# Band probabilities in the bias tile, and two weight slots released by the global heads

### Which function is being tuned?

```python
u = rmsnorm(h, attn_norm_g)
qa, ka, va, qb, kb, vb = split(u @ w_in)
oa = global_axial_attention(qa, ka, va, ...)      # 8 heads, 2 kv heads, all 512 keys, rotary
ob = window_sink_attention(qb, kb, vb, bias, sink)  # 8 heads, 2 kv heads, |i-j| <= 128, band of 384 keys
#   s = qb . kb * scale + bias, masked; softmax over the band and one sink logit; times vb
h = h + concat([oa, ob]) @ w_out
h = h + square(relu(rmsnorm(h) @ w_up)) @ w_down
h = h + sigmoid(rmsnorm(h) @ w_gate) * rmsnorm(p @ w_ple)
out = rmsnorm(h)
```

### Which lines change?

The band's scores with bias, their exponentials and the normalised probabilities are written over the bias tile instead of into `probs`. The band's transposed probabilities go into two new tiles, `pt_band`, that lie over the global keys and values (`kat`, `va`). `probs` and `pt` then belong to the global heads alone, and slots 18 and 19 are given out for units 38 and 39, behind the second `pv_done` (both global products with the values), instead of for units 51 and 52 behind unit 32. The units behind move to other slots: unit 40, for one, waits for unit 24 instead of 26. GpSimd's addition of the validity row waits for the first `pv_done` and is four operations of 384 columns instead of one of 1536. The transfers of two gain vectors move from ahead of unit 50 to ahead of unit 52.

```diff
--- before.py
+++ after.py
@@ -68,6 +68,7 @@
 
 OUT_EARLY = 4
 ATTENTION_DONE = U_OUT + 8
+GLOBAL_DONE = U_KVB + 2.75
 
 
 def turn_of(u):
@@ -76,14 +77,14 @@
 
 
 def allocate():
-    last = {n: -2 for n in NEAR} | {n: U_KVB + min(n - LATE[0], 3) for n in LATE} | {n: ATTENTION_DONE for n in LAST}
+    last = {n: -2 for n in NEAR} | {n: U_KVB + min(n - LATE[0], 3) for n in LATE} | {n: GLOBAL_DONE for n in LAST}
     fills = dict.fromkeys(last, 0)
     slot, fill, before = {}, {}, {}
     for b in range(XB):
         last[b], fills[b] = 5 * b + 0.5, int(b > 0)
     for u in range(UNITS):
         n = min((n for n in last if last[n] < u), key=lambda n: (turn_of(last[n]), n))
-        before[u] = None if last[n] == -2 else ("x", n) if last[n] % 1 else ("u", last[n])
+        before[u] = None if last[n] == -2 else ("pv", 0) if last[n] == GLOBAL_DONE else ("x", n) if last[n] % 1 else ("u", last[n])
         fills[n] += u > 0
         slot[u], fill[u], last[n] = n, 16 * fills[n], u
     return slot, fill, before
@@ -170,14 +171,16 @@
         gate = sb("gate", [P, FOLD], f32)
         final_gain = sb("final_gain", [P, FOLD], f32)
         qt = sb("qt", [P, 2, HEADS * TOK], f32, at=at)
+        pt_at = list(at)
         kat = sb("kat", [P, KVH, SEQ], f32, at=at)
         va = sb("va", [P, TT, KW], f32, at=at)
+        pt_band = [sb(f"pt_band{r}", [P, BT, 2, P], f32, at=pt_at) for r in range(2)]
         bias_at = list(at)
         bias = sb("bias", [P, HEADS // 2, BAND], f32, at=at)
         onehot = sb("onehot", [BUCKETS, PITCH], f32, at=bias_at)
         mask_row = sb("mask_row", [HEADS, PITCH], f32, at=bias_at)
         bias_rows = sb("bias_rows", [HEADS, PITCH], f32, at=bias_at)
-        assert at[0] <= place[0] and bias_at[0] <= at[0]
+        assert at[0] <= place[0] and bias_at[0] <= at[0] and pt_at[0] <= at[0]
 
 
         at = list(place)
@@ -277,6 +280,9 @@
         def rows(s):
             return slice(s * TOK, (s + 1) * TOK)
 
+        def probs_t(r):
+            return pt[r] if 2 * r < NA else pt_band[r - NA // 2]
+
         def used(u):
 
             return (kv_step, GROUPS * (KV_UNITS.index(u) + 1)) if u in KV_UNITS else (unit_used, plain_count(u))
@@ -301,7 +307,7 @@
             def load(u):
                 if BEFORE[u] is not None:
                     kind, n = BEFORE[u]
-                    sp.wait_ge(*((x_squared, TT * (n + 1)) if kind == "x" else used(n)))
+                    sp.wait_ge(*((x_squared, TT * (n + 1)) if kind == "x" else (pv_done, PAIRS // 2) if kind == "pv" else used(n)))
                 sp.dma_start(raw_of(u), weights[u]).then_inc(slot_in[SLOT[u]], 16)
 
             def load_x(b):
@@ -334,7 +340,7 @@
             sp.dma_start(raw_of(0), weights[0]).then_inc(first_w_in[0], 16)
             load_x(1)
             load_bias_parts()
-            late = min(u for u in range(U_OUT, UNITS) if BEFORE[u] and BEFORE[u][1] >= ATTENTION_DONE)
+            late = min(u for u in range(U_OUT, UNITS) if BEFORE[u] and BEFORE[u][0] == "u" and BEFORE[u][1] >= ATTENTION_DONE)
             for u in range(1, UNITS - 1):
                 load(u)
                 if u in (5, 10):
@@ -412,8 +418,9 @@
             pool.tensor_tensor(q_rstd[:, :], q_ms[:, :], half_power[0:TOK, 0:HEADS], ALU.pow).then_inc(q_normed, 1)
             pool.wait_ge(bias_in, 16 * HEADS // 2)
             pool.wait_ge(consts_in["valid"], 16)
-            pool.tensor_tensor(bias[:, :, :], bias[:, :, :], valid[:, :].unsqueeze(1).to_broadcast([P, HEADS // 2, BAND]),
-                               ALU.add).then_inc(bias_ready, 1)
+            pool.wait_ge(pv_done, 1)
+            for n in range(HEADS // 2):
+                pool.tensor_tensor(bias[:, n, :], bias[:, n, :], valid[:, :], ALU.add).then_inc(bias_ready, 1)
             folded_rstd(N_MLP)
             folded_rstd(N_PLE)
             folded_rstd(N_GATE)
@@ -546,7 +553,8 @@
                 if i == NA:
                     pe.wait_ge(turn_ready, 2)
                 for m in range(BT if i >= NA else TT):
-                    out_, in_ = bank[:, S_BANK[i], m * P:(m + 1) * P], probs[:, i % NA, m * P:(m + 1) * P]
+                    out_ = bank[:, S_BANK[i], m * P:(m + 1) * P]
+                    in_ = (bias[:, i - NA, :] if i >= NA else probs[:, i, :])[:, m * P:(m + 1) * P]
                     if i >= NA:
                         last = pe.matmul(out_, in_, turn[:, :, :], start=True, stop=True)
                     else:
@@ -559,7 +567,7 @@
                 pe.wait_ge(pt_dve, r + 1)
                 v, tiles = (vb, BT) if window else (va, TT)
                 for m in range(tiles):
-                    last = pe.matmul(bank[:, S_BANK[2 * r], 0:2 * P], v[:, m, kv * HD:(kv + 1) * HD], pt[r % 2][:, m, :, :],
+                    last = pe.matmul(bank[:, S_BANK[2 * r], 0:2 * P], v[:, m, kv * HD:(kv + 1) * HD], probs_t(r)[:, m, :, :],
                                      start=m == 0, stop=m == tiles - 1)
                 last.then_inc(pv_done, 1)
 
@@ -742,7 +750,7 @@
                 act.wait_ge(neg_done, i + 1)
                 shift, n = neg_max[:, i:i + 1], i - NA
                 if i >= NA:
-                    tile_ = probs[:, n, 0:BAND]
+                    tile_ = bias[:, n, :]
                     act.activation(tile_, tile_, ACT.Exp, bias=shift, scale=1.0, accum_out=row_sum[:, i:i + 1]).then_inc(exp_done, 1)
                     act.wait_ge(consts_in["sinks"], 16)
                     act.activation(sink_exp[:, i:i + 1], shift, ACT.Exp, bias=sink[:, 2 * n:2 * n + 1], scale=1.0).then_inc(sink_exp_done, 1)
@@ -751,17 +759,17 @@
                                    accum_out=row_sum[:, i:i + 1]).then_inc(exp_done, 1)
 
             def normalise(i):
-                w = BAND if i >= NA else SEQ
+                tile_ = bias[:, i - NA, :] if i >= NA else probs[:, i, :]
                 act.wait_ge(exp_done, i + 1)
                 act.wait_ge(inv_done, i + 1)
-                act.activation(probs[:, i % NA, 0:w], probs[:, i % NA, 0:w], ACT.Copy, scale=row_inv[:, i:i + 1]).then_inc(prob_done, 1)
+                act.activation(tile_, tile_, ACT.Copy, scale=row_inv[:, i:i + 1]).then_inc(prob_done, 1)
 
             def probs_out(i):
                 r, tiles = i // 2, BT if i >= NA else TT
                 act.wait_ge(prob_tr, i + 1)
-                if r >= 2:
-                    act.wait_ge(pv_done, r - 1)
-                act.activation(pt[r % 2][:, 0:tiles, i % 2, :], bank[:, S_BANK[i], 0:tiles * P].rearrange("p (m n) -> p m n", m=tiles),
+                if i >= NA:
+                    act.wait_ge(pv_done, PAIRS // 2)
+                act.activation(probs_t(r)[:, :, i % 2, :], bank[:, S_BANK[i], 0:tiles * P].rearrange("p (m n) -> p m n", m=tiles),
                                ACT.Copy).then_inc(pt_act, 1)
 
             def heads_out(r):
@@ -963,10 +971,8 @@
                 dve.wait_ge(scored, i + 1)
                 src, n = bank[:, S_BANK[i], :], i - NA
                 if i >= NA:
-                    if i == NA:
-                        dve.wait_ge(bias_ready, 1)
-                    dve.wait_ge(prob_tr, n + 1)
-                    src = probs[:, n, 0:BAND]
+                    dve.wait_ge(bias_ready, n + 1)
+                    src = bias[:, n, :]
                     dve.scalar_tensor_tensor(src, bank[:, S_BANK[i], 0:BAND], SCALE, bias[:, n, :], op0=ALU.mult, op1=ALU.add).then_inc(biased, 1)
                     dve.wait_ge(biased, n + 1)
                 dve.tensor_reduce(row_max[:, i:i + 1], src, axis=AX.X, op=ALU.max).then_inc(max_done, 1)
@@ -991,9 +997,9 @@
             def probs_out(i):
                 r, tiles = i // 2, BT if i >= NA else TT
                 dve.wait_ge(prob_tr, i + 1)
-                if r >= 2:
-                    dve.wait_ge(pv_done, r - 1)
-                dve.tensor_copy(pt[r % 2][:, 0:tiles, i % 2, :],
+                if i >= NA:
+                    dve.wait_ge(pv_done, PAIRS // 2)
+                dve.tensor_copy(probs_t(r)[:, :, i % 2, :],
                                 bank[:, S_BANK[i], 0:tiles * P].rearrange("p (m n) -> p m n", m=tiles)).then_inc(pt_dve, 1)
 
             find_max(0)
```

### What did one profiled run look like?

How to read it: one execution, slowest core, us unless ns; L and a number is a source line. 1 busy time by engine, 2 the same in 40 slices (tenths; PEclk the granted TensorE clock), 3 DMA queues, 4 the chain that set the end, 5 groups by cost and what they waited for, 6 DMA issues and landing times.

```text
span 631.6 us, 4945 instructions; the slowest of 8 cores (627.8 to 631.6 us)
## 1 busy us (share of the span) xinstructions
PE 469.9 (74%) x2036; PEld 189.5 (30%) x2036; DVE 97.6 (15%) x176; ACT 87.9 (14%) x211; POOL 16.5 (3%) x21
## 2 busy tenths in 40 slices
PE   7999996699999998666666666666566766566663
PEld 3665554485443332111121111111111112112111
DVE  2443338662401000000000000000000000001002
ACT  1441346262320120000010000010000001001002
POOL 0000031300000000000000000000000000000001
PEclk8999998799999999999999999999999899999997
DMA  7999998998999999999999999999999999999991
GB/s 217 330 336 324 320 320 291 323 321 267 298 321 342 343 341 343 324 339 343 339 346 341 322 338 346 336 341 339 338 324 343 333 337 335 335 340 332 337 323 54
DMA packets 32830, 202.52 MB, mean 321 GB/s; under 512 B 4020, under 2 KB 6132, under 8 KB 9128
## 3 DMA queue, kind: packets, MB, share of 16 engines
q1 hardware_dynamic: 32648, 201.94, 95.7%
q10 hardware_dynamic: 160, 0.26, 0.2%
HBM read 201.65 MB, written 0.54 MB: 320 GB/s over the span
## 4 chain that ended last, share of the span: by engine, by line
DMA 58%; PE 20%; DVE 3%; issue 2%; POOL 1%; ACT 0%; POOLq 0%; DVEq 0%; ACTq 0%; SPq 0%
DMA raw<-in_weights 37%; DMA raw_late<-in_weights 16%; PE bank L431 12%; DMA raw_last<-in_weights 5%; PE bank L453 2%; PE bank L456 1%; PE bank L459 1%; PE bank L562 1%; PE bank L541 1%; DVE q_tok L954 1%; PE bank L635 1%; POOL k_rstd L410 0%; PE bank L519 0%; PE bank L553 0%; DVE probs L970 0%
## 5 line engine op out<-in xcount | busy, mean ns | idle before, releaser
L431 PE MATMUL bank<-raw,act_a 128*64 128x512 f32 x384 | 93.6, 612 | 43.1 <-DMA raw<-in_weights 42.6
L431 PE MATMUL bank<-raw,act_b 128*64 128x512 f32 x400 | 95.4, 602 | 35.5 <-DMA raw<-in_weights 34.6
L431 PE MATMUL bank<-raw_late,act_b 128*64 128x512 f32 x192 | 45.8, 601 | 20.1 <-DMA raw_late<-in_weights 19.8
L431 PE MATMUL bank<-raw_late,act_a 128*64 128x512 f32 x184 | 44.0, 602 | 20.1 <-DMA raw_late<-in_weights 20.1
L431 PEld LDWEIGHTS bank<-raw,act_a 128*64 128x64 f32 x384 | 24.2, 138 | 110.0 <-DMA raw<-in_weights 72.4
L431 PEld LDWEIGHTS bank<-raw,act_b 128*64 128x64 f32 x400 | 25.8, 136 | 98.2 <-issue 53.5
L1055 DVE TENSOR_SCALAR y<-bank,rstd 128x512 f32<-128x512 f32 x4 | 3.0, 751 | 291.5 <-PE bank L431 291.5
L827 ACT ACTIVATE y<-bank,rstd 128x512 f32<-128x512 f32 x4 | 2.7, 687 | 293.9 <-PE bank L431 293.9
L453 PE MATMUL bank<-w_hi,x_hi 128*128 128x512 f32 x112 | 35.0, 430 | 5.2 <-ACT w_hi L697 5.2
L456 PE MATMUL bank<-w_lo,x_hi 128*128 128x512 f32 x112 | 32.3, 406 | 0.0
L459 PE MATMUL bank<-w_hi,x_lo 128*128 128x512 f32 x112 | 31.7, 400 | 0.0
(11 more groups left out here) (142 smaller groups left out, 260.3 us busy)
## 6 DMA issues: line engine op xcount, KB each, us to landing
raw<-in_weights SPq DMA_DIRECT2D x123, 1024.0 KB, 33.0
raw_late<-in_weights SPq DMA_DIRECT2D x48, 1024.0 KB, 33.4
raw_last<-in_weights SPq DMA_DIRECT2D x14, 1024.0 KB, 33.0
raw<-in_x SPq DMA_DIRECT2D x4, 1024.0 KB, 19.8
raw<-in_weights SPq DMA_DIRECT2D x4, 256.0 KB, 26.3
bias<-bias_scratch SPq DMA_DIRECT2D x4, 192.0 KB, 20.1
h<-in_x SPq DMA_DIRECT2D x2, 256.0 KB, 26.2
cos<-in_c_cos SPq DMA_DIRECT2D x1, 256.0 KB, 25.4
```

Source lines behind the costliest of these rows:

```text
L431: last = pe.matmul(bank[rows(b // 2), banks[b % 2], :], act, raw_of(u)[:, cols(b)], start=start, stop=stop)
```

### How fast was the old version?

| | before |
|---|---|
| time, median of 2 runs | 653.19 us (652.64 to 653.73) |
| the profiled execution, its own time | 633.41 us |
| its span, slowest core (all cores) | 631.6 us (627.8 to 631.6) |
| TensorE matmul busy | 469.9 us, 74% |
| VectorE, ScalarE, GpSimd busy | 97.6, 87.9, 16.5 us |
| DMA, main queue, share of 16 engines | 95.7% |
| bytes moved, mean rate | 202.52 MB, 321 GB/s |
| chain that ended last, by engine | DMA 58%, PE 20%, DVE 3% |
| mean granted TensorE clock, cores of either die | 0.979 and 0.982 |

### Did it help?

New time over old: 0.9959, so close to no change.

| | before | after |
|---|---|---|
| time, median | 639.2 us (42 runs) | 635.64 us (43 runs) |
| ratio to before | | 0.9959, 95% interval 0.994 to 0.9978 |
| profiled execution, its own time | 633.41 us | 633.21 us |
| its span, slowest core (all cores) | 631.6 us (627.8 to 631.6) | 631.4 us (625.0 to 631.4) |
| TensorE matmul busy | 469.9 us | 467.3 us |

The change makes the kernel 0.4% faster, about 2.6 us (0.0041 of 639 us). Medians include executions that the chip disturbed, and the two runs known ahead of the prediction, 653.19 us, were both far above that median; ratios are of undisturbed runs only, and the conclusions rest on them.

A forecast was written before the change was run, and what follows sets the result against it. The prediction took the weight stream to bound the kernel and summed 653.2 us before, less 1.0 us for the dip at 156 to 164 us and about 0.4 us more, to 651.8 us, range 648.8 to 653.8 us.

The forecast's parts named there:

- the weight stream sets the end: Whole kernel: weight loads bound it, DMA on the chain of waits from 239.77 us; only removing idle DMA time pays.
- TensorE is not what ends last through the attention: Attention: TensorE is busy but does not end last there and has slack ahead of the weight stream; no gain counted.
- the dip of the DMA share at 156 to 164 us closes: Behind the output units: units 38 and 39 go at about 146 us, unit 40 at 149.8; 1.0 us lost before is won.
- 1.0 us plus 0.4 us: Gain subtracted in the forecast: 1.0 us lost at 156 to 164 us, and about 0.4 us more.
- the dip at 140 to 148 us stays: Around the attention: units 36 and 37 still wait for unit 22, ahead of the new release; 1.8 us stays lost.
- GpSimd's addition of 3.41 us gains and loses nothing that ends last: Band's validity addition: begun at about 140 us in four parts, it is done before the first score is biased; no effect.
- no new hole opens at unit 50 and behind: Later loads: slots stay 20; the rival, a hole of some 3 us, meant 656 us; chance of over 2% slower 0.02.
- The sum: Whole kernel: 653.2 us before, less 1.0 and about 0.4 us, for 651.8 us.
- The first term of the sum: Whole kernel before the change: its time was taken as 653.2 us.

### Why was the prediction right in direction and wrong in size?

The main cause of the gain, where TensorE runs at full clock as in the profiles of before and after, is the moved GpSimd addition, of which the prediction said that it does nothing. With only that addition delayed behind the first global product, the kernel before took 0.9924 of its time (0.9902 to 0.9946), and with the whole change but for the slots 0.9963 (0.9937 to 0.999); the slots without the move gave 0.9936 (0.991 to 0.9962) on one chip and 0.9998 (0.9963 to 1.0033) on another. By these ratios alone the two parts can't be ranked, as the intervals overlap and the kernels ran at unlike clocks. Profiles at full clock rank them: over 100 to 180 us the stream of weights gained 4.0 us with the addition alone moved, 2.1 us with the slots alone, and 4.0 us with both. So do the mean spans of cores at a mean clock of 0.97 to 0.99: 4.3 us shorter with the addition moved, 2.8 (8 cores only) and, on the other chip, 1.1 us shorter with the slots alone. The two parts fill the same idle time.

At a clock of 0.81 in this stretch the ranking is not the same. Cores with a mean clock of 0.92 to 0.94 were 5.0 us shorter with the slots alone, 4.0 us with the addition moved and 7.0 us with both. These are means over 16 to 112 cores, from runs in which the clock fell as it did, so they are a hint and not a test.

- That the weight stream sets the end held. After the change too the chain of waits is DMA for 64% of the span, and from 180 to 600 us the mean busy share of the 16 DMA engines (the DMA share) is 0.98 or more in every 20 us in both kernels. Only idle time of these engines could be won. That TensorE is not what ends last through the attention, and has slack there, did not hold for the dips: from 140 us on the chain of waits runs almost wholly over TensorE, up to 239.77 us before the change and up to 200.33 us after it, where this piece begins:

```profile
200.33 69.62 DMA raw<-in_weights x2
```

  TensorE's steps release the slots, and a slot that comes free late is what left the DMA engines idle.
- That the dip of the DMA share at 156 to 164 us closes, because slots 18 and 19 go out behind the global products, held. With the slots alone the mean share of the cores in 150 to 160 us rose from 0.945 to 0.994. The prediction's 1.0 us plus 0.4 us for this was a little small beside 2.1 us of stream. It counted idle engines and hardly the lower rate (287 GB/s in 150 to 160 us before, 300 with the slots alone).
- That the dip at 140 to 148 us stays, because the load of weight unit 36 still waits until TensorE has used unit 22 and so freed its slot, was the step that failed. The wait did stay; its end moved. Unit 36 was issued 31.1 us after VectorE had begun its last multiplication of the queries before, and 26.6 us after it now. With the addition put back it was 30.9 us, and the share in 140 to 150 us, 0.821 before and 0.995 after, was 0.815.
- That GpSimd's addition of 3.41 us gains and loses nothing that ends last was the reason for that miss. The prediction asked when its result is needed (at the band's first score, over 50 us later) and not what runs beside it. It ran from 112.78 to 116.19 us beside VectorE's multiplication, which began at 112.90 us and took 4.36 us, of which 1.07 us lie behind the addition's end; free, it takes 1.22 us. The addition thus cost VectorE 3.14 us, on the chain from the queries over TensorE's transposes and the scores to the key and value steps. Another 1.4 us of the 4.5 came with TensorE, which waited 5.80 us there: its granted clock was a mean of 0.71 in 112 to 120 us and 0.72 in 120 to 124 us on core 7, and 1.00 after, and its eight transposes took 1.94 us instead of 1.06. The split of that rest was not tried by itself. Tripling the addition at the old place took the issue of unit 36 to 37.5 us, the share in 140 to 150 us to 0.529, and the time from the whole change's 0.9896 to 1.0008 of before on the same chip. At its new place the addition still holds VectorE a little: on core 7 two subtractions took 0.88 and 1.49 us instead of 0.56 and 0.69.
- The Trainium skill says in "SBUF — State Buffer", under "Who interferes with whom", that a VectorE instruction with two SBUF inputs contends with a GpSimd instruction that reads SBUF, as its second input comes through the read interface that the two share. The traces agree: the operations of VectorE that stretched (1.22 to 4.36 us, 0.54 to 3.83, 0.68 to 3.90) all have two such inputs.
- That no new hole opens at unit 50 and behind, the way in which the time would have ended on the other side, held: the DMA share was 0.98 to 1.01 in every 20 us from 180 to 600 us, on every core.

The sum was therefore 1.4 us, or a ratio of 0.998, against about 2.6 us and 0.9959 measured: the addition's term was missing. The first term of the sum was mis-sized too, and by far more: it took 653.2 us for the kernel before, from two runs, which over 42 runs is 639.2 us. That alone put the forecast of 651.8 us and its range of 648.8 to 653.8 us above the measured 635.64 us.

The 4.0 us of stream did not all reach the end. In the profiled executions the spans of the slowest core differ by 0.2 us only (the medians of the eight cores by about 2). One part of the loss is the rate: from 180 to 600 us it was 337.5 GB/s after and 338.6 before as the mean of the cores, which over 420 us is 1.4 us. The other is the end. The end of the stream on core 7 after the change, in stretches of 5 us (busy time of TensorE, its weight loads, VectorE, ScalarE and GpSimd; granted clock, DMA share, GB/s), tells how:

```profile
605.00:610.00 5.00, 3.13 (x14) 0.63 (x10) 0.00 (x0) 0.00 (x0) 0.00 (x0) 1.00 0.85 295
610.00:615.00 5.00, 3.87 (x16) 1.06 (x16) 0.00 (x0) 0.00 (x0) 0.00 (x0) 1.00 0.29 116
615.00:620.00 5.00, 4.25 (x20) 1.38 (x21) 0.00 (x0) 0.00 (x0) 0.00 (x0) 1.00 0.08 33
```

Before, the same core had these:

```profile
605.00:610.00 5.00, 2.34 (x12) 0.58 (x12) 0.00 (x0) 0.00 (x0) 0.00 (x0) 1.00 0.99 316
610.00:615.00 5.00, 3.80 (x18) 0.98 (x18) 0.00 (x0) 0.00 (x0) 0.00 (x0) 1.00 0.95 337
615.00:620.00 5.00, 4.51 (x20) 1.40 (x22) 0.00 (x0) 0.00 (x0) 0.00 (x0) 1.00 0.26 101
```

Behind 605 us the shares add up to 6.1 us of all 16 engines, against 11.0 us before: most of the work was done some 5 us earlier, but a small rest ran on, and the last weights that TensorE waited for let it start at 617.68 us, against 617.41 us before. The last piece counts, and the lag varies by core: cores 2, 3 and 4 ended at 625.0, 625.4 and 626.5 us. What sets the lag was not tried.

### What carries over to other kernels?

Ask of every GpSimd operation not only when its result is needed but which VectorE operations run beside it: one of two inputs, on the way to the release of a weight slot, was held for nearly the whole length of a GpSimd addition that nobody waited for. In a kernel bound by a stream of loads, follow each dip of the DMA share back to the wait of the queue's next load and from there along the whole chain that ends this wait; a load that waits for the same event still gains if the event moves. Two remedies for one idle stretch need not add up (2.1 and 4.0 us of stream gave 4.0 at full clock), so measure each alone. And before two kernels' times are compared, look at the granted clocks of the cores behind them: on the chip where the whole change showed 0.9896, 112 of 152 cores of the kernel before had a mean clock of 0.92 to 0.94 and were 4.7 us longer than its others.

### What did the runs show of the hardware?

- Two-input operations of VectorE and GpSimd on on-chip memory hardly overlapped in these runs: 1.22 us of work, begun 0.12 us behind an addition of 3.41 us, took 4.36 us, and the addition took no longer; a second addition, begun while VectorE's operation still ran, took 5.42 us.
- TensorE was granted 0.81 of 2.4 GHz, which is between its levels of 1.2 and 2.4 GHz, in whole stretches in which it was busy throughout, from 140 to 160 us on cores 0 to 3 in one profile of the whole change and on all eight cores in one profile of the kernel with the addition at its old place; eight matmuls with the values took 2.27 us there and 1.89 us at full clock. With the slots waiting on TensorE, the share in 140 to 150 us was 0.594 there against 0.815 at full clock.
- The stream of a core does not end at full rate: on core 7 after the change the mean share of its 16 DMA engines fell to 0.29 and then 0.08 over the last 10 us.
